# Constants moved behind the turned activations, and three reorderings, in a two-block transformer kernel

### What does this kernel compute?

```python
def first_block(x, ...):
    h = rms_norm(x, norm_mix)
    aq, ak, av, rq, rk, rv, rg, ga, gr = split(h @ w_in)
    att = sliding_window_attention(aq, ak, av, att_sinks)
    ret = head_group_norm(retention_chunkwise(rq, rk, rv), ret_gn_gain) * silu(rg)
    merged = sigmoid(ga) * (att @ w_att_o) + sigmoid(gr) * (ret @ w_ret_o)
    x = x + merged @ w_out
    h = rms_norm(x, norm_ffn)
    x = x + (silu(h @ w_gate) * (h @ w_up)) @ w_down
    return rms_norm(x, final_norm)

def second_block(x, ...):
    proj = rms_norm(x, ln_mix) @ w_in
    x = x + concat(gmlp(proj), banded_attention(proj)) @ w_out
    return x + peer_ffn(rms_norm(x, ln_ffn))

def peer_ffn(x):            # 8 heads, for each token the 16 best of 128 * 128 experts
    q = x @ w_query
    cand = the sums of the 16 best scores of either half of the keys
    best, e = top_k(cand, 16)
    h = gelu(einsum("thkd,td->thk", expert_u[e], x))
    return einsum("thk,thkd->td", softmax(best) * h, expert_v[e])
```

### What does the change do?

Four edits. The buffer of the gain columns and the input's turned rows (32 columns of gains, 128 bytes on each partition, ahead of xn) is allocated behind hT instead of ahead of it. ScalarE splits the first two return columns ahead of the last evictions of the input chunks, and the other two between the first and the second quarter of the next weights; VectorE follows in the same order. The first chunk of the FF output begins with quarter 1, which goes to banks 2 and 3, and takes quarter 0 second; both quarters are given back behind quarter 0. In head 0 of the experts the second eight candidates and their experts come ahead of two column remainders, and the scale of the second row tile comes behind the first dot instead of ahead of head 0.

```diff
         x_sb = sb("x_sb", [P, TB, D])
+        hT = [sb("hT_hi", [P, KD, S], f32r), sb("hT_lo", [P, KD, S], f32r)]
         gains_xT = sb("gains_xT", [P, G_COLS + TB * D])
         gains = gains_xT[:, 0:G_COLS]
         xn = gains_xT[:, G_COLS:G_COLS + TB * D].rearrange("p (b d) -> p b d", b=TB)
-        hT = [sb("hT_hi", [P, KD, S], f32r), sb("hT_lo", [P, KD, S], f32r)]
...
                 if c > 8:
                     hi_at(c + 1, n=(1024 if c + 1 < C_ATT else 512))
+                if c == C_ATT - 1:
+                    hi_columns("ret", (0, 1), gain=G_RET)
                 chunk_out(c, c % 2, lambda b: proj[:, b, GA + (c - 8) * CHUNK:GA + (c - 7) * CHUNK], ACT.Sigmoid, scale=scale_of(SC_MIX))
                 if c == 8:
                     root("ret", TB * RH)
-            hi_columns("ret", gain=G_RET)
+            hi_at(13, n=512, quarters=(0,))
+            hi_columns("ret", (2, 3), gain=G_RET)
+            hi_at(13, n=512, quarters=(1, 2, 3))
             nc.scalar.preload_act_table(ACT.Sqrt)
-            hi_at(13, n=512)
...
             lo_at(12, n=512)
-            lo_columns("ret", gain=G_RET)
-            lo_at(13, n=512)
+            lo_columns("ret", (0, 1), gain=G_RET)
+            lo_at(13, n=512, quarters=(0,))
+            lo_columns("ret", (2, 3), gain=G_RET)
+            lo_at(13, n=512, quarters=(1, 2, 3))
...
                     if k in after:
                         query_lo(*after[k])
+                    if k in then:
+                        then[k]()
...
             out2_row(1, 1)
+            second_eight()
             one_lo_columns("norm4_01", 0, 1)
-            second_eight()
+            experts_of(0, 8, TOPK)
             one_lo_columns("norm4_11", 1, 1)
             variance("norm4", 1)
-            experts_of(0, 8, TOPK)
-            peer_scale(1)
...
-                expert_head(n, n % 2, 0, ..., after=remainders.get(n, {}))
+                expert_head(n, n % 2, 0, ..., after=remainders.get(n, {}), then={} if n else {0: lambda: peer_scale(1)})
...
-                for q, b in [(q, b) for b in range(TB) for q in range(4)] if last_f else [(q, b) for q in range(4) for b in range(TB)]:
+                quarters = (1, 0, 2, 3) if f == 0 else range(4)
+                if f == 0:
+                    tr_ready(n_ff)
+                for q, b in [(q, b) for b in range(TB) for q in range(4)] if last_f else [(q, b) for q in quarters for b in range(TB)]:
                     k, n = q // 2, q % 2
                     if b == 0:
                         pe.wait_ge(lo_ready, 4 * c + q + 1)
-                    if q == 0:
+                    if q == 0 and f > 0:
                         tr_ready(n_ff + f)
                     if f == 0 and k == 0:
                         pe.wait_ge(g_free[2 * n + b], C_DOWN // 2 + (1 - n))
                     last = three(gemm[2 * n + b][:], [a[:, 2 * f + k, :] for a in ffT], [w[:, q, 0:CHUNK] for w in w_split], b,
                                  f == 0 and k == 0, last_f and k == 1)
-                    done(q, b, last)
+                    if f > 0 or q > 1:
+                        done(q, b, last)
+                    elif q == 0 and b == TB - 1:
+                        last.then_inc(w_used, 2)
```

More of the change, by code:

```diff
@@ L1577, in soft, with expert_head @@
                 V.tensor_scalar(g_soft[par][:], g_exp[par][:], g_inv[:], None, ALU.mult).then_inc(soft_ready, 1)
-            def expert_head(n, par, b, scores=(), next_head=True, parts_at=(1, 3, 5, 7), after={}):
+            def expert_head(n, par, b, scores=(), next_head=True, parts_at=(1, 3, 5, 7), after={}, then={}):
                 soft(n, par)
@@ L1639, in _ @@
                 steps = me.n
-                expert_head(n, n % 2, 0, scores=late_scores.get(n, ()), parts_at=(3, 5, 7, 9) if n == 1 else (1, 3, 5, 7), after=remainders.get(n, {}))
+                expert_head(n, n % 2, 0, scores=late_scores.get(n, ()), parts_at=(3, 5, 7, 9) if n == 1 else (1, 3, 5, 7), after=remainders.get(n, {}), then={} if n else {0: lambda: peer_scale(1)})
             PER = me.n - steps
```

### What does the profiler show before the change?

The page is one execution under the profiler, slowest core; times in us unless marked ns, Lnnn a source line. Parts: engine busy times, 40 slices in busy tenths (PEclk is TensorE's granted clock), DMA queues, the critical chain, the costliest instruction groups (busy, mean ns, idle before and its releaser), DMA issues.

```text
span 1185.5 us, 13282 instructions
## 1 busy us (share of the span) xinstructions
PE 1056.2 (89%) x3820; PEld 662.6 (56%) x3820; DVE 809.5 (68%) x1695; ACT 612.8 (52%) x1347; POOL 319.0 (27%) x283
## 2 busy tenths in 40 slices
PE   8999999999999999997999998878777777877777
PEld 7788878888887877884545444423222222332232
DVE  5663656755545587878697787766776677667755
ACT  7464554454444466926564655445444444543453
POOL 1000000100000000013454544454545444554451
PEclk9999999999999999998999999998999999999999
DMA  8463337955534655569999999999999999999997
GB/s 321 144 208 110 125 124 236 321 179 177 177 117 154 223 189 204 178 213 389 386 420 422 421 421 422 421 422 421 420 422 421 421 419 422 414 423 421 423 422 292
DMA packets 95761, 369.50 MB, mean 312 GB/s; under 512 B 6544, under 2 KB 30104, under 8 KB 63072
## 3 DMA queue, kind: packets, MB, share of 16 engines
q0 software_dynamic: 38464, 273.46, 56.0%
q1 hardware_dynamic: 57248, 95.45, 23.8%
HBM read 367.82 MB, written 1.06 MB: 311 GB/s over the span
## 4 chain that ended last, share of the span: by engine, by line
PE 49%; DMA 20%; DVE 15%; issue 7%; POOL 4%; ACT 3%; SPq 1%; POOLq 0%; DVEq 0%; ACTq 0%
DMA uv_ring<-in_peer_uv,expert 19%; PE gemm L1682 12%; PE gemm L1684 12%; PE gemm L1683 12%; PE gemm L2092 8%; DVE uv_ring L1570 5%; POOL uv_ring L479 4%; PE trb L1676 2%; PE mmb L1764 1%; DVE hit L1519 1%; DVE hit L1517 1%; DVE picked L1520 1%; DMA x_sb<-in_x 1%; ACT diag L934 1%; DVE w_both L976 1%
## 5 line engine op out<-in xcount | busy, mean ns | idle before, releaser
L2092 PE MATMUL gemm<-uv_ring,diag 128*128 128x512 f32 x1020 | 488.3, 620 | 113.0 <-ACT diag L934 112.8
L479 POOL DMA_INDIRECT uv_ring<-in_peer_uv,expert x256 | 307.8, 1202 | 398.4 <-PE gemm L2092 269.4
L1570 DVE CUSTOM_DVE_ANT_0 uv_ring<-uv_ring,gains_xT 128x1024 f32<-128x1024 f32 x256 | 309.1, 1222 | 139.3 <-DMA uv_ring<-in_peer_uv,expert 139.2
L2092 PEld LDWEIGHTS gemm<-uv_ring,diag 128*128 128x128 f32 x1020 | 188.0, 195 | 385.7 <-ACT diag L934 211.7
L976 DVE TENSOR_TENSOR w_both<-raw,w_both 128x1024 fp32r<-128x1024 f32 (+1 forms) x184 | 193.1, 1061 | 153.0 <-ACT w_both L532 152.3
L532 ACT ACTIVATE w_both<-raw 128x1024 fp32r<-128x1024 f32 (+1 forms) x184 | 168.7, 927 | 184.2 <-PE gemm L1684 182.1
L1683 PE MATMUL gemm<-w_both,hT_hi 128*128 128x512 f32 (+1 forms) x592 | 230.1, 389 | 0.0
L1682 PE MATMUL gemm<-w_both,hT_hi 128*128 128x512 f32 (+1 forms) x544 | 218.4, 401 | 5.3 <-DVE w_both L976 5.1
L928 ACT ACTIVATE hid_g<-hid,scales 128x1 f32<-128x1 f32 x256 | 74.9, 293 | 282.0 <-DVE hid L1570 280.0
L1684 PE MATMUL gemm<-w_both,hT_lo 128*128 128x512 f32 (+1 forms) x544 | 211.3, 388 | 0.0
L1683 PEld LDWEIGHTS gemm<-w_both,hT_hi 128*128 128x128 f32 x592 | 112.0, 189 | 28.3 <-issue 7.0
(11 more groups left out here) (277 smaller groups left out, 902.1 us busy)
## 6 DMA issues: line engine op xcount, KB each, us to landing
raw<-in_w_in SPq DMA_DIRECT2D x30, 1024.0 KB, 5.0
raw<-in_w_gate SPq DMA_DIRECT2D x22, 512.0 KB, 3.7
raw<-in_w_up SPq DMA_DIRECT2D x22, 512.0 KB, 4.7
raw<-in_w_down SPq DMA_DIRECT2D x22, 512.0 KB, 3.2
raw<-in_w_out SPq DMA_DIRECT2D x8, 1024.0 KB, 4.9
uv_ring<-in_peer_uv,expert POOLq DMA_INDIRECT x258, 13.3
raw<-in_w_ret_o SPq DMA_DIRECT2D x4, 1024.0 KB, 5.1
raw<-in_peer_w_query SPq DMA_DIRECT2D x4, 1024.0 KB, 5.1
```

The lines of the kernel that those rows point to most:

```text
L479: nc.gpsimd.indirect_dma_start(out=uv_ring[k % RING][:, 0:width], out_offset=None, in_=peer_uv, in_offset=bass.IndirectOffsetOnAxis(ap=exp ...
L1570: V.tensor_tensor_reduce(out=u_row, in0=u_row, in1=xn[:, b, :], scale=1.0, scalar=0.0, op0=ALU.mult, op1=ALU.add, accum_out=hid[par][:, k: ...
L2092: last = nc.tensor.matmul(gemm[2 * b + n][:], diag[k % 4][:], uv_ring[k % RING][:, D + n * CHUNK:D + (n + 1) * CHUNK], start=(begin and k ...
```

### How long did it take before?

| | |
|---|---|
| time, median of 3 | 1188.39 us (1187.71 to 1189.77) |
| the profiled execution: time, span | 1187.22 us, 1185.5 us |
| TensorE busy | 1056.2 us (89%) |
| VectorE busy | 809.5 us (68%) |
| ScalarE busy | 612.8 us (52%) |
| chain that ended last | TensorE 49%, DMA 20%, VectorE 15%, issue 7% |
| granted TensorE clock, mean | 0.986 |

### Did it help?

The edit saved 1.1% of the run time.

The kernel takes 1175.26 us after the change (1175.13 to 1175.31) against 1188.05 us before on the same chip: 12.8 us off, ratio 0.9889, 95% interval 0.9873 to 0.9904 (11.4 to 15.1 us). The profiled execution's span went from 1185.5 to 1173.5 us. The forecast was 1176.7 us, range 1172 to 1184.

What follows compares the result with a forecast made beforehand. TensorE was taken to set the pace up to about 530 us, then gathers at some 421 GB/s, the end following their start. Terms 6.5 + 1.8 + 1.4 + 2.0 = 11.7 us off gave 1176.7 us, range 1172 to 1184.

Steps and rivals of the forecast that it cites:

- The place of hT sets the time of a multiplication: Multiplications with hT: on ffT's grid, 33 chunks of 48 gain 5 ns each, 7.9 us, counted as 6.5 us.
- The return columns close gaps of TensorE: Around the second return columns and next weights: eviction 1.25 us sooner closes gaps of 0.53, 0.40, most of 1.12; 1.8 us.
- The FF output begins with free banks: At the FF output's start: beginning with the banks already free hides TensorE's 1.50 us gap; 1.4 us.
- Head 0: VectorE's order in the experts' head 0: dots start 2.5 to 3 us sooner, gathers' rate may eat part; 2.0 us.
- Rival, that the dots slow down in the new place of the normed rows: In the experts' dots: each of 256 costs 10 ns more; part of the 1191 us case, slower given 0.03.
- the later release of the first two quarters: At the FF output: it starves the second output weights; part of the same 1191 us case, slower given 0.03.

### Why was the prediction right in time and direction, and where its terms were off?

The gain has two halves of about the same size. The largest single cause is the buffer move, which puts hT (the turned activations, the stationary operand of most multiplications with weights) on a multiple of 512 bytes: 6.7 us of the 12.8, measured with the move alone (1188.27 to 1181.61 us) and no instruction reordered. The other half, 6.6 us, comes from the three reorderings together (1181.70 us with them alone), of which VectorE's order in head 0 of the experts is 3.2 us (1185.20 us against 1188.45 with that alone).

- **The place of hT sets the time of a multiplication (forecast 6.5 us, measured 6.7).** The prediction read it from multiplications with hT taking 394 ns and those with ffT 389, and from hT lying 128 bytes off. The runs showed it: in an undisturbed stretch, with hT 128 bytes off a multiple of 512 the step from start to start is 232.4 ns in either order of the buffers, and on a multiple of 512 it is 226.7 ns in either order; 256 bytes off is 226.7 as well. The Trainium skill, "SBUF — State Buffer", Specifications (TRN2), gives 16-byte cachelines; by that line alone both places would be equal, as 128 is a multiple of 16, and the measured 5.7 ns say that they are not. Under Operand start alignment the same page of the Trainium skill has an fp32 operand start at a multiple of its element size, and adds "This is about legality, not speed": both places are legal here, and one of them costs 2.5% of each multiplication in such a stretch.
- **The size of that term: near the sum, by other parts.** The prediction took 5 ns from the duration column and 1,584 multiplications, 7.9 us, less 1.4 us for late input chunks held by VectorE. The 5.7 ns of the undisturbed stretch do not hold everywhere. The mean step over all multiplications with hT that follow one another directly went from 232.3 ns before to 227.8 with the move alone, 4.5 ns: behind a break in the stream, such as a group of transposes, the first four steps are alike at either place (the second to the fourth about 232 ns in both). 1,536 of the multiplications lie ahead of the first gather; 4.5 ns on each are an estimated 6.9 us, and with the move alone the first gather came 5.56 us earlier (6.1 to 6.2 against two other kernels with hT off the grid, whose first gathers stand at 528.85 and 528.93). Placed along the span, the lead grew by 1.58 us in the first 528 multiplications, up to the return columns, by 3.21 in the next 720, up to the FF output, and by 0.77 in the 288 behind it. In the FF output, whose stationary operand is ffT, nothing was gained or lost (the next columns came at 415.25 instead of 420.01, 4.76 us earlier, where its start was 4.79 earlier). So part was lost in the input chunks, as the prediction had it, but also in the second block, where it had none. What takes it there was not isolated, and that the two errors left the sum so near is in part luck.
- **The return columns close gaps of TensorE (forecast 1.8 us, measured 2.6).** This term was too small. From the turning of the first return columns to the first multiplication with the return weights it took 15.48 us before (166.59 to 182.07) and 12.88 after (164.94 to 177.82); with the reorderings alone 12.87, with the move alone 15.47. The prediction added idle marks, 0.53 + 0.40 + 1.12 = 2.05 us, and took off some. All three gaps closed. But an idle mark counts from the modelled end of a multiplication, 0.39 us behind its start, while in a stream the next one starts 0.23 us behind it. From start to start the stretch with the second transposes went from 2.34 us (169.99 to 172.33) to 1.21 (168.32 to 169.53) and the step at the next weights from 1.51 (174.96 to 176.47) to 0.22 (172.16 to 172.38), 2.42 us together. The remaining 0.18 us are slower steps, most of them right behind the third gap.
- **The FF output begins with free banks (forecast 1.4 us, measured 1.3).** The 1.50 us gap of TensorE ahead of it went; 0.27 us of it came back ahead of the second quarter. From the last transposes ahead of the FF output to the next ones, behind its first 24 multiplications, it took 7.62 us before (357.49 to 365.11) and 6.28 after (350.03 to 356.31), the same 6.28 with the reorderings alone. It was not run by itself.
- **Head 0 (forecast 2.0 us, measured 3.2).** The prediction saw the dots start 2.5 to 3 us sooner and took off a part, since the gathers' rate might swallow it. That discount was the step that failed: the first dot came 3.21 us sooner behind the first gather, and 2.75 (by the traces) to 3.2 us (by the medians) reached the end. In the window from 545 to 590 us of the kernel before, the gathers moved 382 GB/s against 422 from 590 to 650 us. They were held by the ring: its ninth gather waited 5.64 us until TensorE had added a row, which follows that row's dot.
- **Rival, that the dots slow down in the new place of the normed rows.** They did not: one of the 256 takes 1223 ns on average after the change, 1222 before. Nor did the later release of the first two quarters starve the FF output: ahead of its 264 multiplications TensorE sat idle 0.1 us in all after the change.

In total the terms were forecast at 6.5 + 1.8 + 1.4 + 2.0 = 11.7 us, and 12.8 came (interval 11.4 to 15.1). Two terms were too small, the return columns by 0.8 us and head 0 by 0.8 to 1.2; the difference of 1.1 us in the sum is itself within the noise, as are the 0.5 us by which the parts measured alone (6.7 and 6.6) exceed the whole.

### What carries over to other kernels?

Where the same multiplication takes a few ns more with one stationary tile than with another, compare the tiles' byte offsets first: a spacer or a swap of two allocations costs no instruction, and it pays on most multiplications of a stream. Count a gap of a pipelined engine from start to start, not by its idle mark. And before a lead is discounted because a transfer stage follows, read that stage's rate in the very window: here it was below its later rate, and most of the lead on the consumer that frees its buffers came through.

### What did the runs show of the hardware?

The offset of the stationary operand has a price: a 128x128 float32r load with its 128x512 multiplication runs every 232.4 ns at 128 bytes off a multiple of 512, and every 226.7 ns at 0 and at 256 off, in undisturbed stretches at a granted clock of 1.00, which is the level of 2.4 GHz. Other offsets were not run. Over the whole trace the mean steps are 232.3 and 227.8 ns, as the first four steps behind a break in the stream don't differ. The mean duration of the weight loads themselves hardly differs in the records (189 ns before, 188 after), so it is open whether the load or the start of the multiplication behind it takes the 5.7 ns.
